# A two-layer decoder step: three buffers for the convolution, another order of VectorE and GpSimd work per slot, and another order of first slots and weight loads

**Profiler page.** The page is one execution under the profiler, slowest core; times in us unless marked ns, Lnnn a source line. Parts: engine busy times, 40 slices in busy tenths (PEclk is TensorE's granted clock), DMA queues, the critical chain, the costliest instruction groups (busy, mean ns, idle before and its releaser), DMA issues.

```text
span 498.5 us, 8290 instructions; the slowest of 8 cores (494.2 to 498.5 us)
## 1 busy us (share of the span) xinstructions
PE 414.7 (83%) x2270; PEld 195.8 (39%) x2312; DVE 393.6 (79%) x501; ACT 308.0 (62%) x452; POOL 249.7 (50%) x305
## 2 busy tenths in 40 slices
PE   1657479598888888788889999989999999999990
PEld 1323133243334343343334445445444455444440
DVE  1868948999999999999979866867887775787555
ACT  4478688999888988889875233425725434433322
POOL 0456758867777777445657521324543641232121
PEclk9998687999999999999999999989999999999995
DMA  7999999997873344322335535522313322322175
GB/s 222 260 170 235 188 201 184 174 188 94 198 190 128 126 128 129 120 75 103 98 113 149 148 128 135 199 85 85 125 49 107 92 75 85 107 84 87 68 265 201
DMA packets 30868, 69.77 MB, mean 140 GB/s; under 512 B 2435, under 2 KB 15747, under 8 KB 30806
## 3 DMA queue, kind: packets, MB, share of 16 engines
q1 hardware_dynamic: 19350, 57.17, 36.5%
q0 software_dynamic: 11472, 12.06, 18.2%
HBM read 63.64 MB, written 18.36 MB: 164 GB/s over the span
## 4 chain that ended last, share of the span: by engine, by line
PE 39%; DVE 17%; DMA 12%; issue 12%; ACT 10%; POOL 7%; SPq 1%; DVEq 0%; ACTq 0%; POOLq 0%; another core or an unknown queue 0%
PE PA L301 10%; PE PO L469 10%; PE PG L301 8%; DMA W_in<-a_w_in 7%; DMA HG<-a_w_in 3%; DVE WK L733 3%; ACT L553 3%; PE PR L327 3%; POOL HG L1084 3%; DVE WK L759 3%; DMA XR<-x_p 2%; PE PO L276 2%; DVE XR L772 2%; DVE HG L819 2%; DVE ST L766 2%
## 5 line engine op out<-in xcount | busy, mean ns | idle before, releaser
L301 PE MATMUL PG<-UT,W_in 128*128 128x512 bf16 x504 | 123.2, 393 | 7.7 <-DMA W_in<-a_w_in 7.0
L301 PE MATMUL PA<-UT,W_in 128*128 128x512 bf16 x498 | 117.1, 385 | 2.5 <-DVE UT L717 1.6
L469 PE MATMUL PO<-W_out,HG 128*128 128x512 bf16 x450 | 103.6, 379 | 5.5 <-POOL HG L1084 4.3
L733 DVE SCALAR_TENSOR_TENSOR WK<-PA,VT,WK 128x511 f32<-128x511 f32 (+2 forms) x96 | 71.6, 746 | 10.8 <-ACT WK L535 3.8
L301 PEld LDWEIGHTS PG<-UT,W_in 128*128 128x128 bf16 x512 | 50.6, 100 | 69.6 <-issue 15.3
L544 ACT ACTIVATE WK<-PG 128x1024 f32<-128x1024 f32 x32 | 32.8, 1024 | 66.8 <-PE PG L301 66.8
L301 PEld LDWEIGHTS PA<-UT,W_in 128*128 128x128 bf16 x512 | 49.6, 99 | 57.5 <-issue 5.1
L469 PEld LDWEIGHTS PO<-W_out,HG 128*128 128x128 bf16 x464 | 44.7, 98 | 61.5 <-issue 9.1
L1116 POOL COPY ST<-EXT 128x15 f32<-128x15 f32 x32 | 12.1, 380 | 100.4 <-ACT EXT L575 100.4
L717 DVE TENSOR_TENSOR UT<-PO,VT 128x1024 bf16<-128x1024 bf16 x30 | 36.4, 1212 | 28.1 <-PE PO L276 28.1
L1084 POOL TENSOR_TENSOR HG<-WK 128x1024 bf16<-128x1024 f32 x16 | 37.7, 2355 | 30.8 <-DVE WK L759 30.8
(11 more groups left out here) (174 smaller groups left out, 642.7 us busy)
## 6 DMA issues: line engine op xcount, KB each, us to landing
XR<-x_p SPq DMA_DIRECT2D x34, 512.0 KB, 6.2
XN<-x_p SPq DMA_DIRECT2D x30, 512.0 KB, 6.0
x_p<-XR SPq DMA_DIRECT2D x16, 512.0 KB, 3.3
y_p<-XR SPq DMA_DIRECT2D x16, 512.0 KB, 2.8
W_in<-b_w_in POOLq DMA_DIRECT2D x4, 1024.0 KB, 20.4
W_in<-a_w_in POOLq DMA_DIRECT2D x2, 1024.0 KB, 28.1
W_out<-a_w_out POOLq DMA_DIRECT2D x2, 1024.0 KB, 36.5
W_out<-b_w_out POOLq DMA_DIRECT2D x2, 1024.0 KB, 16.4
```

The source lines that it names most:

```text
L301: last = e.matmul((PG if half else PA)[:, ci, :], lhsT=W_in[l][:, k, m * 128:(m + 1) * 128], rhs=ut[:, k, :], start=(k == 0), stop=(k == N ...
L469: last = e.matmul(bank[:, half, :], lhsT=hg[:, k, s * 128:(s + 1) * 128], rhs=W_out[l][:, k, half * 512:(half + 1) * 512], start=(k == 0), ...
L733: e.scalar_tensor_tensor(out=xc, in0=PA[:, ci, 0:T - d], scalar=vcol(c, V_CW0 + k), in1=xc, op0=ALU.mult, op1=ALU.add).then_inc(dve_conv, 1)
```

**Starting point.**

| What | Before |
|---|---|
| time, median of 3 runs (lowest to highest) | 499.38 us (499.07 to 499.86) |
| profiled execution: its own time, span of its slowest core | 500.06 us, 498.5 us |
| busy over the span: PE, DVE, ACT, POOL | 83%, 79%, 62%, 50% |
| busy from 160 to 180 us (layer 0): PE, DVE, ACT, POOL | 17.27, 18.79, 17.87, 14.69 us of 20 |
| busy from 380 to 420 us (layer 1): PE, DVE, ACT, POOL | 39.07, 27.29, 18.19, 18.10 us of 40 |
| granted TensorE clock, 40 to 60 and 60 to 80 us | 0.78, 0.76 |
| share of the 16 DMA engines from 40 to 100 us | 1.10 |
| PE's wait for `W_in<-a_w_in` (L301, `PG`) | 7.0 us, once |
| ACT's waits for `keep_h` before the first tap (L535 <- L766) | 10.3 us, 11 times |

**Task.**

```python
def recurrent_layer(x, conv_buf, h0, ...):              # layer 0
    u = rmsnorm(x, g)
    xb, gate = jnp.split(u @ w_in, 2, axis=-1)          # 1024 -> 2 x 1024
    xc = causal_conv(xb)                                # 4 taps and a bias
    r = sigmoid(blockdiag(xc, w_r) + b_r); ig = sigmoid(blockdiag(xc, w_i) + b_i)
    log_a = -8 * r * softplus(-lam); a = exp(log_a)
    b = sqrt(1 - exp(2 * log_a)) * ig * xc
    h[t] = a[t] * h[t-1] + b[t]                         # scan over time
    return x + (h * silu(gate)) @ w_out

def pool_layer(x, ...):                                 # layer 1
    xb, gate = jnp.split(rmsnorm(x, g) @ w_in, 2, axis=-1)
    z = grouped(window_mean(xb) - xb) * scale           # windows 2, 4, 8, 16
    return x + (z * silu(gate)) @ w_out
# then a last rmsnorm
```

**Change tried.**

`XC` gets a third buffer, which lies in the two `EXT` tiles of layer 1; the first tap of slot t waits for slot t-3 and not t-2, and the first `ext_in` of layer 1 waits for the pair 14. VectorE does `vmul(t-1)` between the two convolutions of a slot and `keep_h` right behind the scan. GpSimd does `gate_h(t-2)` behind `a_squared(t-1)` in slot t, where it did `gate_h(t-1)` at the end of slot t. At the start GpSimd scales two of the first four blocks, ScalarE loads its function table early, the transposes of block 4 come later, small constants of VectorE come earlier; the loads of `W_out`, of the second layer's weights and of the residual's rows are issued some slots later.

```diff
-        XC, A2M, TR, ... = [pair(0), pair(1)], pair(3), ...
+        XC, A2M, TR, ... = [pair(0), pair(1), EXTP[:, :, 31:]], pair(3), ...
 # pe
-                if t == 0:
-                    transposes(4)
...
                     lru_gates(t, 0)
+                    if t == 0:
+                        transposes(4)
 # act: conv_tap
-                if t >= 2 and ci == 0:
-                    e.wait_ge(pool_hg, t - 1)
-                    e.wait_ge(dve_hst, t - 1)
+                if t >= 3 and ci == 0:
+                    e.wait_ge(pool_hg, t - 2)
+                    e.wait_ge(dve_hst, t - 2)
 # act: ext_in
+                else:
+                    e.wait_ge(pool_hg, NP - 1)
+                    e.wait_ge(dve_hst, NP - 1)
 # act: start
+            e.wait_ge(pool_init, 2)
+            e.activation(out=SETC[:, 0:1], in_=NEGH[:, 0:1], func=AF.Exp).then_inc(act_set, 1)
 # dve: start
             scale_first(0)
             e.wait_ge(dve_vt, 1)
-            ut(0)
-            for b in range(1, 4):
-                scale_first(b)
-                if b > 1:
-                    ut(b - 1)
-            ut(3)
+            scale_first(1)
+            for b in range(4):
+                ut(b)
 # dve: slots
+                if t < NP:
+                    conv(t, 0)
                 if 0 < t <= NP:
                     vmul(t - 1)
                 if t < NP:
-                    conv(t, 0)
+                    conv(t, 1)
                     if t == 0:
                         ut(4)
-                    conv(t, 1)
...
                 if 0 < t <= NP:
                     bterm(t - 1)
                     scan(t - 1)
+                    keep_h(t - 1)
                 for b in blocks(t)[-1:]:
                     ut(b)
-                if 0 < t <= NP:
-                    keep_h(t - 1)
 # pool: start
+            for b in range(2, 4):
+                e.wait_ge(act_rs, 2 * b + 2)
+                e.tensor_scalar(out=XS0[b], in0=XN0[b][:, :], scalar1=SS[:, b:b + 1], scalar2=0.0,
+                                op0=ALU.mult, op1=ALU.add).then_inc(pool_xs0, 1)
 # pool: slots
                 if 0 < t <= NP:
                     a_squared(t - 1)
+                if 1 < t <= NP:
+                    gate_h(t - 2)
...
-                if 0 < t <= NP:
+                if t == NP:
                     gate_h(t - 1)
...
-                if t == 0:
-                    w_out_dma(0, 0)
-                    w_out_dma(0, 1)
-                elif t == 2:
-                    w_in_dma(1, 0, 0)
-                    w_in_dma(1, 0, 1)
-                elif t == 3:
-                    w_in_dma(1, 1, 0)
-                    w_in_dma(1, 1, 1)
-                elif t == 4:
+                if t in (1, 2):
+                    w_out_dma(0, t - 1)
+                elif 4 <= t < 8:
+                    w_in_dma(1, (t - 4) // 2, t % 2)
+                elif t == 8:
                     e.dma_start(out=W_grp[:], ...)
-                elif t == 5:
-                    w_out_dma(1, 0)
-                    w_out_dma(1, 1)
+                elif t in (9, 10):
+                    w_out_dma(1, t - 9)
 # sp: slots
-                if t < 4:
-                    load_xr(t)
+                if 3 <= t < 7:
+                    load_xr(t - 3)
```

More of the change, by code:

```diff
@@ L92, in build_program @@
         XCB = sb("XCB", [128, 2, T], BF16)
-        EXT = [sb("EXT%d" % i, [128, 31 + T], F32) for i in range(2)]
+        EXTP = sb("EXTP", [128, 2, 31 + T], F32)
+        EXT = [EXTP[:, i, :] for i in range(2)]
         VT = sb("VT", [128, NCH, 12], F32)
@@ L102, in build_program @@
         NEGH = sb("NEGH", [128, 1], F32)
+        SETC = sb("SETC", [128, 1], F32)
         ST = sb("ST", [128, NCH, 19], F32)
@@ L115, in pair @@
             return WK[:, 1024 * i:1024 * i + 1024].rearrange("p (c t) -> p c t", t=T)
-        XC, A2M, TR, SG, TI = [pair(0), pair(1)], pair(3), [pair(4), pair(2)], [pair(5), pair(6)], pair(7)
+        XC, A2M, TR, SG, TI = [pair(0), pair(1), EXTP[:, :, 31:]], pair(3), [pair(4), pair(2)], [pair(5), pair(6)], pair(7)
         WIN = WK[:, 7168:7695]
@@ L131, in build_program @@
         W0F = [ub[:, :, :].rearrange("p c t -> p (c t)").bitcast(F32).rearrange("p (k n) -> p k n", n=256) for ub in (UT[1], HG[1])]
-        XSR = WK[0:TS, 0:1024]
-        E0 = WK[:, 1024:2048].rearrange("p (c t) -> p c t", t=128)
+        XSR = WK[0:TS, 1024:2048]
+        E0 = WK[:, 0:1024].rearrange("p (c t) -> p c t", t=128)
         RAW0 = WK[0:TS, 2048:3072]
@@ L203, in build_program @@
         act_ea = sem("act_ea")
+        act_set = sem("act_set")
         act_ln = sem("act_ln")
@@ L237, in build_program @@
         pool_cast = sem("pool_cast")
+        pool_xs0 = sem("pool_xs0")
         pool_xs = sem("pool_xs")
@@ L259, in xs_ready @@
         def xs_ready(e, b):
-            if b < 4:
+            if b < 2:
                 e.wait_ge(dve_xs, b + 1)
+            elif b < 4:
+                e.wait_ge(pool_xs0, b - 1)
             else:
@@ L510, in square @@
                 src = XN0[b] if b < 4 else XN[b % 2]
-                junk = XS0[b] if b < 4 else XS[:, :]
+                junk = XS0[b] if b < 4 else XS0[2] if b == 5 else XS[:, :]
                 if b < 4:
@@ L515, in square @@
                     e.wait_ge(ld_xn[b % 2], 16 * (b // 2 - 1))
-                    e.wait_ge(pe_tr, b)
+                    e.wait_ge(pe_tr, 4 if b == 5 else b)
                 e.activation(out=junk, in_=src[:, :], func=AF.Square, accum_out=SS[:, b % 4:b % 4 + 1]).then_inc(act_sq, 1)
@@ L531, in conv_tap @@
                     e.wait_ge(pe_tr, 4)
-                if t >= 2 and ci == 0:
-                    e.wait_ge(pool_hg, t - 1)
-                    e.wait_ge(dve_hst, t - 1)
-                e.activation(out=XC[t % 2][:, ci, :], in_=PA[:, ci, :], func=AF.Identity, scale=vcol(c, V_CW0 + 3),
+                if t >= 3 and ci == 0:
+                    e.wait_ge(pool_hg, t - 2)
+                    e.wait_ge(dve_hst, t - 2)
+                e.activation(out=XC[t % 3][:, ci, :], in_=PA[:, ci, :], func=AF.Identity, scale=vcol(c, V_CW0 + 3),
                              bias=vcol(c, V_CB)).then_inc(act_xc, 1)
@@ L666, in act @@
                     conv_tap(t, 0)
-                    for b in blocks(t)[:1]:
-                        square(b)
-                        rstd(b)
+                    if t:
+                        for b in blocks(t):
+                            square(b)
+                            rstd(b)
                     conv_tap(t, 1)
@@ L673, in act @@
                     else:
+                        for b in blocks(t):
+                            square(b)
+                            rstd(b)
                         e.wait_ge(dve_der, 6)
-                        square(5)
-                        rstd(5)
                     tanhs(t, 0)
@@ L720, in vmul @@
             def vmul(t):
-                xc = XC[t % 2]
+                xc = XC[t % 3]
                 e.wait_ge(act_th, 4 * t + 4)
@@ L731, in conv @@
                         e.wait_ge(dve_conv, 4 * n + 2 - k)
-                    xc = XC[t % 2][:, ci, d:T]
+                    xc = XC[t % 3][:, ci, d:T]
                     e.scalar_tensor_tensor(out=xc, in0=PA[:, ci, 0:T - d], scalar=vcol(c, V_CW0 + k), in1=xc,
@@ L738, in conv @@
                 e.wait_ge(dve_conv, 4 * n + 3)
-                xc = XC[t % 2][:, ci, 0:3]
+                xc = XC[t % 3][:, ci, 0:3]
                 e.tensor_tensor(out=xc, in0=xc, in1=HC[:, c, :], op=ALU.add).then_inc(dve_conv, 1)
             def bterm(t):
-                xc = XC[t % 2]
+                xc = XC[t % 3]
                 e.wait_ge(act_em, t + 1)
@@ L756, in scan @@
                     c = 2 * (t % 4) + ci
-                    h = XC[t % 2][:, ci, :]
+                    h = XC[t % 3][:, ci, :]
                     e.wait_ge(act_ea, 2 * t + ci + 1)
@@ L764, in keep_h @@
                 e.wait_ge(dve_scan, 2 * t + 2)
-                h = XC[t % 2][:, :, T - 1:T]
+                h = XC[t % 3][:, :, T - 1:T]
                 e.tensor_tensor(out=HSTp[:, 2 * j:2 * j + 2, :], in0=h, in1=h, op=ALU.max).then_inc(dve_hst, 1)
@@ L958, in dve @@
                 e.memset(EXT[ci][:, 0:16], 0.0).then_inc(dve_z, 1)
+            e.wait_ge(pool_init, 2)
+            for g, w in enumerate(POOL_W):
+                e.tensor_copy(out=RC[:, g, :], in_=IOTI).then_inc(dve_rc, 1)
+                e.wait_ge(dve_rc, 3 * g + 1)
+                e.tensor_scalar(out=RC[:, g, :], in0=RC[:, g, :], scalar1=float(w), scalar2=None, op0=ALU.min).then_inc(dve_rc, 1)
+                e.wait_ge(dve_rc, 3 * g + 2)
+                e.reciprocal(out=RC[:, g, :], in_=RC[:, g, :]).then_inc(dve_rc, 1)
             e.wait_ge(pe_vec, 1)
@@ L1055, in cast @@
                     e.wait_ge(pe_ri, n - 1)
-                e.tensor_copy(out=XCB[:, ci, :], in_=XC[t % 2][:, ci, :]).then_inc(pool_cast, 1)
+                e.tensor_copy(out=XCB[:, ci, :], in_=XC[t % 3][:, ci, :]).then_inc(pool_cast, 1)
```

(10 more changed lines are left out.)

**Forecast.** It took VectorE to bound layer 0's slots and TensorE layer 1; 499.4 - 9 + 9 + 2 - 4 = 497.4 us, with 495.0 likeliest as some slots may gain the whole 1.2 us; range 484 to 503.

**Outcome.** The kernel now needs 4.7% more time.

| What | Before | After |
|---|---|---|
| median | 499.23 us | 522.5 us (522.22 to 523.61) |
| ratio, 95% interval | 1 | 1.0472 (1.0452 to 1.0492) |
| span of the slowest core, profiled | 498.5 us | 521.9 us |

The kernel became 4.7% slower.

The account below looks back on a forecast made before the run.

Parts of the forecast that it names:

- Late outputs in slots 5, 9 and 13: TensorE, layer 0: a new tile's output rows wait for the later gate product, 3 us in each of three slots, 9 us lost.
- The stall of `keep_h`: VectorE, layer 0: `keep_h` behind the scan needs about 0.15 us, not 1.61; 0.8 us gained in some eleven slots, 9 us.
- The plain slots: Layer 0: ScalarE's own work and a fix-up collision with the GpSimd pair keep the plain slot nearer 13.3 us.
- its way to slower: Layer 0: fix-up and product stall behind two GpSimd operations every slot, late outputs cost 4 us three times; 505 us, slower 0.29.
- The start: Start of kernel: fewer residual rows compete with the input weights, 3 us gained, and 1 us for the shared scaling.
- The first `ext_in`: First `ext_in` of layer 1: it waits for a gate product too, 2 us lost.

**Why the prediction was wrong.**

The forecast was 495.0 us (484 to 503), from a sum of 497.4; the kernel took 522.5. The main cause of the slowdown is the GpSimd order: with `gate_h` put back at the end of the slot, and all else as changed, the ratio to the kernel before fell from 1.0472 to 0.9987, some 24 us. Its larger part is in three slots: 16.9 of the 23.4 us by which the slowest core's span grew. The forecast saw the late output rows and priced them at about a half, and the gain on VectorE that was to pay for them did not come. Between the sum and the measurement lie 25 us, by the slots of the slowest cores: 9 for that gain and 4.6 for slots that became longer instead, 7.9 for the late outputs, and some 5 for a start that was 1.1 us late and not 4 early, less 1.2 for the first `ext_in`.

**Late outputs in slots 5, 9 and 13, where the first output rows of a tile wait for its last gate product: 9 us forecast, 16.9 us measured.** This term had the mechanism right and was mis-sized. The gate product came 3.5 us later in the slot (5.94 us after the decays began, 2.47 before), close to the 3.3 us forecast, and TensorE stood idle for 5.07 us ahead of the output rows, with the inputs and gates that ScalarE needs queued behind them. What the sum left out is the clock: behind that wait the granted clock was 0.56 and the 16 matmuls of `out` took 6.35 us instead of 3.61. With TensorE kept busy by other matmuls during the wait, and the gate product as late as in the changed kernel, the clock stayed at 1.00, `out` took 3.61 us and the three slots took 6.8 us less. With the gate product put ahead of the squares in these three slots alone, and no added matmuls, they were another 8.9 us shorter, close to the 9 us that the forecast gave the lateness. They were then still 1.2 us longer than before (44.9 against 43.8), in line with the lengthening of the other slots. The Trainium skill, "TensorE: Matmul & The Clock Gate", section "Wait — 56ns, not 53.3ns?", gives 426.7 ns from start to start for matmuls of 512 columns at the low clock and 215.7 at the full one; the trace agrees: weight loads came 0.43 us apart in the slow stretch (168.35, 168.78, 169.21 us), and behind it, at a granted clock of 1.00, two matmuls began 0.21 us apart (175.88, 176.09 us).

**The stall of `keep_h`: a gain of 9 us forecast, none measured.** The forecast took VectorE as what bounds the slots, and the 1.6 us that `keep_h` spent on two columns as VectorE's loss, to be had back by moving it. Both parts of this step failed. Moving it alone in the kernel before gave a ratio of 1.0021: `keep_h` fell to 0.17 us and `vmul`, the next operation with two inputs in SBUF, rose from 1.21 to 2.28. So the stall does not belong to the stalled instruction; it belongs to the gate product's 2.35 us, and the next such operation pays. In the changed kernel that is the convolution's fix-up of three columns. There VectorE was busy 9.1 us less in all (384.5 against 393.6), but this won no time: it waited 29.2 us for ScalarE's first tap, where it had waited 3.8 (the late outputs are in this too). The Trainium skill, "SBUF — State Buffer", section "Who interferes with whom", states that a VectorE instruction with two SBUF inputs and a GpSimd instruction that reads SBUF exclude each other for a whole instruction. The trace agrees: `keep_h` ended with the gate product (169.65 and 169.64 us), and where `vmul` took its place, `vmul` ended 1.08 us behind it.

**The plain slots, the eight others from 6 to 15: 13.3 us forecast, 14.5 measured (13.9 before).** Two GpSimd operations one behind the other now lie over VectorE's first convolution, and `vmul` lies between the convolutions. The three-column fix-up took 0.75 to 1.13 us (0.16 before), ending with the gate product, the cast that the gates need took 1.41 us (0.61) beside `vmul`, and ScalarE waited 44.8 us in all for the gates' matmuls (4.7 before; the late outputs are in this too). The forecast named this collision as its way to slower, at 505 us; the terms it gives there, no gain and three late outputs of 4 us, add up to 499.4 + 12 + 2 - 4 = 509.4, still 13 us short. With the gate product back at the end of the slot the plain slots took 14.0 us, with `vmul` in front as well 13.7, so 13.3 was reached in no run. With the gate product back, `vmul` in front of the convolutions in place of between them saves 1.4% (ratio 0.9848 against 0.9987); with the gate product late, the two ratios can't be told apart (1.0429 and 1.0472).

**The start: a gain of 4 us forecast.** The wait for the weights fell from 7.0 to 1.2 us, and the decays of pair 2 began 2.6 us earlier (67.28 against 69.88 us); longer slots had used that up two pairs later. With the gate product back at the end of the slot and `vmul` back in front, the remaining parts of the change gave 491.8 us, 1.5% less than before, and the decays of pair 4 came 5.1 us earlier. That is near the 4 us forecast, but it holds the third buffer and the moved `keep_h` as well as the loads and first slots; the parts were not run one by one, so whether the term was right is not shown.

**The first `ext_in`: a loss of 2 us forecast.** It waited 5.2 us for a gate product, but from the decays of pair 15 to the end the kernel after takes only 0.8 us more (247.4 against 246.6 us).

**What to carry to other kernels.**

When a producer moves later in a schedule that repeats, look for the rare slot in which an engine that works in program order stands at its consumer with other work queued behind; that slot, and not the plain one, can set the result. An idle stretch of TensorE can be paid twice, as a wait and as slow matmuls after it (8.9 and 6.8 us in three slots here), so price both. A short instruction that is shown as long beside one of another engine (`keep_h`, 1.61 us and 0.17 without the gate product) need not own that time: before counting it as gain, look at whether the next instruction meets the same one, and whether its engine would still set the pace.

**What the runs showed of the hardware.**

- In the 6.3 us behind a wait of 5.07 us without matmuls the granted clock was 0.56; where 18 matmuls, 4.04 us, filled the wait, it was 1.00.
- A GpSimd cast with one input was held up by a VectorE product with two: in slot 9 it took 1.41 us beside `vmul`, ending 0.47 us behind it, and 0.61 us where `vmul` came earlier.
- The same gate product (128 x 1024) took 2.35 us when both its inputs lay in one tile (`WK`), and 1.99 us when the convolution's buffer was the one in `EXTP`. The reason is open.
